# Second half of the first feed-forward moved into the expert stage's unit stream

**Trace summary.** One profiled execution on the slowest core, in us unless ns is written; L12 is line 12 of the kernel. 1 busy time (PEld: TensorE's weight loads), 2 busy tenths in 40 slices (PEclk: granted clock), 3 DMA queues, 4 the chain that ended last, 5 costly groups with the idle time before them and its releaser, 6 DMA issues. The chain is left out here.

```text
span 3019.8 us, 44304 instructions
## 1 busy us (share of the span) xinstructions
PE 2691.5 (89%) x16052; PEld 1822.0 (60%) x16052; DVE 1895.8 (63%) x3722; ACT 1257.0 (42%) x2745; POOL 722.2 (24%) x654
## 2 busy tenths in 40 slices
PE   8979999878777778889899999898999999899998
PEld 6668868323233333345555555697866677678876
DVE  7966568666766766976666655565566744554432
ACT  5622232434434443555555554454335355322221
POOL 0221110444444435434334344100000000100000
PEclk9999999989998899999999999999999999999999
DMA  4120022999999999999999999654321112222231
GB/s 154 67 86 4 33 97 92 403 419 405 405 405 377 395 407 421 409 401 420 419 419 414 420 419 419 235 167 150 126 98 57 56 63 67 84 98 91 90 129 47
DMA packets 126708, 714.72 MB, mean 237 GB/s; under 512 B 14024, under 2 KB 16968, under 8 KB 58952
## 3 DMA queue, kind: packets, MB, share of 16 engines
q0 software_dynamic: 73728, 536.90, 43.2%
q1 hardware_dynamic: 51656, 173.37, 16.4%
q10 hardware_dynamic: 1152, 2.10, 0.2%
HBM read 707.07 MB, written 7.86 MB: 237 GB/s over the span
## 5 line engine op out<-in xcount | busy, mean ns | idle before, releaser
L2096 POOL DMA_INDIRECT uv_rows<-in_peer_uv,expert_ids x384 | 448.4, 1168 | 461.8 <-PE expert_total L2178 266.2
L2178 PE MATMUL expert_total<-uv_rows,h 128*128 128x512 f32 x768 | 360.5, 607 | 51.5 <-ACT h L2320 51.2
L2155 PE MATMUL expert_total<-uv_rows,h 128*128 128x512 f32 x768 | 355.3, 605 | 36.8 <-ACT h L2310 35.7
L2576 DVE CUSTOM_DVE_ANT_0 uv_rows<-uv_rows,h_tok 128x1024 f32<-128x1024 f32 x192 | 234.0, 1226 | 187.1 <-DMA uv_rows<-in_peer_uv,expert_ids 187.1
L2582 DVE CUSTOM_DVE_ANT_0 uv_rows<-uv_rows,h_tok 128x1024 f32<-128x1024 f32 x192 | 232.7, 1224 | 146.7 <-DMA uv_rows<-in_peer_uv,expert_ids 143.3
L2155 PEld LDWEIGHTS expert_total<-uv_rows,h 128*128 128x128 f32 x768 | 140.1, 190 | 249.0 <-issue 144.0
L2178 PEld LDWEIGHTS expert_total<-uv_rows,h 128*128 128x128 f32 x768 | 137.4, 191 | 236.2 <-issue 120.3
L397 DVE TENSOR_TENSOR ffn_in_w_lo<-ffn_in_w,ffn_in_w_hi 128x1024 fp32r<-128x1024 f32 x86 | 107.0, 1244 | 145.3 <-ACT ffn_in_w_hi L347 137.6
L2305 ACT ACTIVATE uv_rows<-uv_rows 128x1 f32<-128x1 f32 x256 | 51.8, 202 | 326.3 <-DVE uv_rows L2576 322.5
L2155 PE MATMUL expert_total<-uv_spare,h 128*128 128x512 f32 x128 | 90.0, 842 | 103.2 <-ACT h L2310 103.2
L2316 ACT ACTIVATE uv_rows<-uv_rows 128x1 f32<-128x1 f32 x256 | 51.6, 202 | 311.6 <-DVE uv_rows L2582 307.6
(11 more groups left out here) (573 smaller groups left out, 6730.0 us busy)
## 6 DMA issues: line engine op xcount, KB each, us to landing
ffn_in_w<-in_ffn_w_in SPq DMA_DIRECT2D x86, 512.0 KB, 3.5
mix_w<-in_w_in SPq DMA_DIRECT2D x39, 512.0 KB, 3.5
ffn_half_w<-in_ffn_w_in SPq DMA_DIRECT2D x30, 512.0 KB
ffn_out_w<-in_ffn_w_out SPq DMA_DIRECT2D x7, 1408.0 KB, 6.3
last_w<-in_ffn_w_out SPq DMA_DIRECT2D x7, 1408.0 KB, 6.3
w_in<-in_w_in SPq DMA_DIRECT2D x19, 512.0 KB, 3.5
wq_w<-in_peer_wq SPq DMA_DIRECT2D x15, 512.0 KB, 3.4
uv_rows<-in_ffn_w_in SPq DMA_DIRECT2D x14, 512.0 KB
```

Source lines behind the costliest of these rows:

```text
L2096: nc.gpsimd.indirect_dma_start(out=uv[first + j].rearrange("p a d -> p (a d)"), out_offset=None, in_=uv_tab, in_offset=bass.IndirectOffset ...
L2155: mm = nc.tensor.matmul(total[:, t % 2, half], diag[:, b], v[b][:, half * T:(half + 1) * T], start=False, stop=False)
L2178: mm = nc.tensor.matmul(total[:, t % 2, half], diag[:, b], v[b][:, half * T:(half + 1) * T], start=False, stop=False)
L2576: a.tensor_tensor_reduce(out=u[b], in0=u[b], in1=h_tok[:, t], scale=1.0, scalar=0.0, op0=ALU.mult, op1=ALU.add, accum_out=dot[:, b:b + 1]) ...
```

**Starting point.**

| what | before |
|---|---|
| time, median of 3 | 3020.64 us (3017.14 to 3030.09) |
| profiled execution | 3021.67 us, span 3019.8 us |
| granted TensorE clock over the span | 0.965 |
| busy: TensorE / VectorE / ScalarE | 2691.5 (89%) / 1895.8 (63%) / 1257.0 (42%) us |
| expert tiles 2 and 3, 1690 to 1886 us of them | DMA share 1.00, 419 GB/s |
| behind the tiles, 1900 to 1950 us | TensorE busy 47.59 us, clock 1.00, 173 GB/s |
| second half, first matmul to last | 1950.26 to 2169.99 us |

**Computes.**

```python
def peer_ffn(h, wq, keys, u_tab, v_tab):          # per token: 8 heads x 16 experts
    ...
        ug = jnp.take(u_tab, idx, axis=0)
        act = jax.nn.gelu(jnp.einsum('td,thkd->thk', xb, ug).astype(jnp.float32), approximate=False)
        vg = jnp.take(v_tab, idx, axis=0)
        return jnp.einsum('thk,thkd->td', (gate * act).astype(xb.dtype), vg)

def _swiglu(x, w_in, w_out):                      # w_in 1024 x 5632, w_out 2816 x 1024
    gate, up = jnp.split(x @ w_in, 2, axis=-1)
    return (jax.nn.silu(gate) * up) @ w_out

def second_block(...):
        x = x + 0.5 * _swiglu(_rmsnorm(x, n1_g[l]), ffn1_w_in[l], ffn1_w_out[l])
        h = _rmsnorm(x, n2_g[l])
        ... = jnp.split(h @ w_in[l], split_points, axis=-1)
        ...
```

**Modification.**

`second_half_ffn` goes. The list of units doubles: the second 256 tokens follow the first as units 68 to 135 of the same stream, with the same functions `high_unit` (cast), `low_unit` (subtract), `ffn_unit` (matmuls) and `take_ffn` (evacuation). The split weights have three places (PARTS) where the expert stage had two. The raw weights have two places while the tiles run (RAW, three before) and four after that, the further two in the rows of the first gather group (`uv_spare`), once its last slot is used. The second half uses four PSUM banks in turn, the first half two. For `mixer_in` one weight block is split ahead and not two.

```diff
-RAW = 3
+RAW, PARTS = 2, 3
...
-UNITS1 = ([(0, n, 0, KD) for n in range(2 * KF)] + [(1, n, k, min(KD, KF - k)) for n in range(KD) for k in range(0, KF, KD)]
-          + [(0, 0, 0, AHEAD_REST)])
+UNITS_OF = [(0, n, 0, KD) for n in range(2 * KF)] + [(1, n, k, min(KD, KF - k)) for n in range(KD) for k in range(0, KF, KD)]
+N_UNITS, N_BLOCKS = len(UNITS_OF), 2 * KF + KD
+UNITS1 = [(half, *unit) for half in range(2) for unit in UNITS_OF]
 IN_TILES = N_UNITS - 8
+PLACE = [j % RAW if j < IN_TILES else j % (2 * RAW) for j in range(2 * N_UNITS)]
+PLACE_BEFORE = [max((i for i in range(j) if PLACE[i] == PLACE[j]), default=None) for j in range(2 * N_UNITS)]
...
-        f_hi, f_lo = held("ffn_half_w_hi", SLOT, KD, P), held("ffn_half_w_lo", SLOT, KD, P)
+        f_hi, f_lo = sb("ffn_half_w_hi", PARTS, KD, P, dt=F32R), sb("ffn_half_w_lo", PARTS, KD, P, dt=F32R)
...
-        f_raw = [f_raw_two[:, 0], f_raw_two[:, 1], uv_late[:, 2, 1].rearrange("p (k n) -> p k n", n=P)]
+        f_raw = [rows[:, j].rearrange("p (k n) -> p k n", n=P) for rows in (uv_late[:, 2], uv_spare) for j in range(2)]
+        following = Ahead(f_rstd[:, 0:HALF].rearrange("p (k n) -> p k n", n=P), *kept, next_w, 1)
...
         def ffn_bank(n):
+            if n >= N_BLOCKS and n % 4 >= 2:
+                return total[:, 0, n % 2, 0:HALF]
             return scores[:, 8 + 4 * (n % 2):10 + 4 * (n % 2)].rearrange("p a n -> p (a n)")
+
+        def bank_free(n):
+            return n - (1 if n < N_BLOCKS + 2 else 3)
...
-            for j, (_, _, _, count) in enumerate(UNITS1):
-                if j >= RAW:
-                    sp.wait_ge(f_parted, j - RAW + 1)
-                sp.dma_start(f_raw[j % RAW][:, 0:count], unit_source(j)).then_inc(f_in[j % RAW], 16)
+            for j in range(len(UNITS1)):
+                if j == IN_TILES + RAW:
+                    sp.wait_ge(used, GROUPS + T - GROUPS + 1)
+                if PLACE_BEFORE[j] is not None:
+                    sp.wait_ge(f_parted, PLACE_BEFORE[j] + 1)
+                sp.dma_start(f_raw[PLACE[j]][:, 0:UNITS1[j][4]], unit_source(j)).then_inc(f_in[PLACE[j]], 16)
+            sp.wait_ge(f_own, 3 * KF)
+            following.bring(sp)
...
-            for j in range(IN_TILES + 5, N_UNITS):
+            for j in range(IN_TILES + 5, 2 * N_UNITS):
                 ffn_unit(j)
...
             def high_unit(j):
-                count = UNITS1[j][3]
-                act.wait_ge(f_in[j % RAW], 16 * (j // RAW + 1))
-                if j >= SLOT:
-                    act.wait_ge(f_used, j - SLOT + 1)
-                nc.scalar.copy(f_hi[:, j % SLOT, 0:count], f_raw[j % RAW][:, 0:count]).then_inc(f_rounded, 1)
+                count, place = UNITS1[j][4], PLACE[j]
+                act.wait_ge(f_in[place], 16 * PLACE_TURN[j])
+                if j >= PARTS:
+                    act.wait_ge(f_used, j - PARTS + 1)
+                nc.scalar.copy(f_hi[:, j % PARTS, 0:count], f_raw[place][:, 0:count]).then_inc(f_rounded, 1)
...
-            high_unit(IN_TILES + 7)
-            high_unit(N_UNITS)
+            for j in range(IN_TILES + 7, 2 * N_UNITS):
+                high_unit(j)
+                m = j - N_UNITS - 4
+                if m >= 0 and m % 2 == 0 and m < 2 * KF:
+                    silu_ffn(KF + m // 2)
...
-            low_unit(IN_TILES + 7)
-            low_unit(N_UNITS)
-            take_ffn(late.pop(0))
-            assert not late
+            for j in range(IN_TILES + 7, 2 * N_UNITS):
+                low_unit(j)
+                if j == N_UNITS:
+                    take_ffn(late.pop(0))
+                    assert not late
+                for n, unit in enumerate(LAST_UNIT):
+                    if n >= N_BLOCKS and unit == j - PARTS:
+                        take_ffn(n)
+            for n, unit in enumerate(LAST_UNIT):
+                if unit >= 2 * N_UNITS - PARTS:
+                    take_ffn(n)
...
-        gemm(nc, "ffn1_in", w_in, KD, [x_parts], 2 * KF, Swiglu(*a, silu, product, rstd[:, HALF:T]), None, ready, ahead, HALF, RING, True)
-        gemm(nc, "ffn1_out", w_out, KF, [Operand(*a)], KD, AddTo(x, 0.5), None, ahead, following, HALF, SLOT, True)
```

More of the change, by code:

```diff
@@ L145, in __init__ @@
         self.hi, self.lo, self.src, self.weight = hi, lo, src, weight
-class Ready:
-    def __init__(self, hi, lo, n):
-        self.hi, self.lo, self.n = hi, lo, n
 class Norm:
@@ L189, in split, with gemm @@
         nc.gpsimd.tensor_tensor(self.lo, self.raw, self.hi.bitcast(F32), ALU.subtract).then_inc(self.parted, 1)
-def gemm(nc, tag, w, kt, operands, nblocks, evacuation, norm=None, early=None, following=None, width=T, slots=SLOT, written=False):
+def gemm(nc, tag, w, kt, operands, nblocks, evacuation, norm=None, early=None, following=None, width=T, slots=SLOT):
     with ExitStack() as ctx:
@@ L286, in _ @@
         def _(pe):
-            def at_hand_for(i, b):
-                pe.wait_ge(parted, RING * i + b + 1)
-                pe.wait_ge(ev.free, RING * i + b + 1)
             def products(i, b, first_turn=False):
@@ L293, in products @@
                     pe.wait_ge(ev.free, 1)
-                elif not written:
-                    at_hand_for(i, b)
+                else:
+                    pe.wait_ge(parted, RING * i + b + 1)
+                    pe.wait_ge(ev.free, RING * i + b + 1)
                 operand = operands[b % len(operands)]
@@ L299, in products @@
                 for k in range(kt):
-                    if written and k == kt - 1 and RING * i + b + 1 < nblocks:
-                        at_hand_for(i, b + 1)
                     if first_turn and b == 0 and k >= ready and (k - ready) % size == 0:
@@ L323, in _ @@
                     nc.tensor.matmul(total[:, :], norm.ones, norm.sq[:, 0], start=True, stop=True).then_inc(summed, 1)
[L324 to L331, removed]
+            with pe.Fori(1, rounds) as i:
+                for b in range(RING):
+                    products(i, b)
         @block.gpsimd
@@ L1890 @@
 HEAD_HALVES = (slice(0, PH // 2), slice(PH // 2, PH))
-AHEAD_REST = 6
-RAW = 3
+RAW, PARTS = 2, 3
 ROUTED_FIRST, SCORE_AFTER = 5, 2
@@ L1916 @@
 LATE_NEXT = {"split": 76, "square": 77, "low": 79, "sum": 81, "root": 83, "invert": 85}
-UNITS1 = ([(0, n, 0, KD) for n in range(2 * KF)] + [(1, n, k, min(KD, KF - k)) for n in range(KD) for k in range(0, KF, KD)]
-          + [(0, 0, 0, AHEAD_REST)])
-N_UNITS = len(UNITS1) - 1
+UNITS_OF = [(0, n, 0, KD) for n in range(2 * KF)] + [(1, n, k, min(KD, KF - k)) for n in range(KD) for k in range(0, KF, KD)]
+N_UNITS, N_BLOCKS = len(UNITS_OF), 2 * KF + KD
+UNITS1 = [(half, *unit) for half in range(2) for unit in UNITS_OF]
 IN_TILES = N_UNITS - 8
+PLACE = [j % RAW if j < IN_TILES else j % (2 * RAW) for j in range(2 * N_UNITS)]
+PLACE_BEFORE = [max((i for i in range(j) if PLACE[i] == PLACE[j]), default=None) for j in range(2 * N_UNITS)]
+PLACE_TURN = [PLACE[:j + 1].count(PLACE[j]) for j in range(2 * N_UNITS)]
 UNIT_TICK = [30 + 15 * j // 4 + (2 if j >= 2 * KF else 0) for j in range(IN_TILES)]
@@ L1924, with experts @@
 LOW_AT = {tick - 2: (j,) for j, tick in enumerate(UNIT_TICK)}
-LAST_UNIT = [j for j, (table, _, first, count) in enumerate(UNITS1[:N_UNITS]) if first + count == (KF if table else KD)]
+LAST_UNIT = [j for j, (_, table, _, first, count) in enumerate(UNITS1) if first + count == (KF if table else KD)]
 TAKE_AT = {UNIT_TICK[j] + 2: (n,) for n, j in enumerate(LAST_UNIT) if j < IN_TILES and UNIT_TICK[j] + 2 < 2 * SLOTS}
 SILU_AT = {UNIT_TICK[2 * m] + 2: (m,) for m in range(KF)}
-TAKEN_LATE = [n for n in range(len(LAST_UNIT)) if (n,) not in TAKE_AT.values()]
-def experts(nc, w, x, weight, keys, consts, uv_tab, norm_after, ffn_in, ffn_out, ffn_weight, keep):
+TAKEN_LATE = [n for n in range(N_BLOCKS) if (n,) not in TAKE_AT.values()]
+def experts(nc, w, x, weight, keys, consts, uv_tab, norm_after, ffn_in, ffn_out, ffn_weight, next_w, kept):
     with ExitStack() as ctx:
@@ L1949, in sb @@
             return ctx.enter_context(nc.sbuf_tensor(name, [P, *shape], dt))
-        f_rstd = keep.enter_context(nc.sbuf_tensor("ffn_rstd", [P, T], F32))
+        f_rstd = sb("ffn_rstd", T)
         with ExitStack() as routing:
@@ L1964, in experts @@
             h_tok = of("h_tok", TT, D)
-        def held(name, *shape):
-            return keep.enter_context(nc.sbuf_tensor(name, [P, *shape], F32R))
-        f_x_hi, f_x_lo = held("ffn_half_x_hi", KD, HALF), held("ffn_half_x_lo", KD, HALF)
-        f_hi, f_lo = held("ffn_half_w_hi", SLOT, KD, P), held("ffn_half_w_lo", SLOT, KD, P)
-        f_raw_two = sb("ffn_half_w", SLOT, KD, P)
+        f_x_hi, f_x_lo = sb("ffn_half_x_hi", KD, HALF, dt=F32R), sb("ffn_half_x_lo", KD, HALF, dt=F32R)
+        f_hi, f_lo = sb("ffn_half_w_hi", PARTS, KD, P, dt=F32R), sb("ffn_half_w_lo", PARTS, KD, P, dt=F32R)
         a_rest = [sb(f"ffn_half_a_{n}_rest", KF - 2, HALF, dt=F32R) for n in ("hi", "lo")]
@@ L1995, in experts @@
         ids = sb("expert_ids", 2, ID_SLOTS, dt=U32)
```

(83 more changed lines are left out.)

1 line of the change is left out of this document (removed).

**Forecast.** The prediction took TensorE to bound the second half, with 30 of 220 us not products. Less 3 us of small waits and 1 us at the next stage, 26 us saved gave 2995 us, between 2985 and 3009.

**After the run.** New time over old: 0.9904, so faster.

The change made the kernel faster: 2992.2 us, median of five runs (2987.03 to 2999.41), against 3020.64 us; the ratio is 0.9904, 95% interval 0.988 to 0.9928. The profiled execution took 2995.34 us with a span of 2993.5 us.

What follows compares the result with a forecast made beforehand.

Steps and rivals of the forecast that it cites:

- the two hand-overs: Second half's seams: 4.1 us until the new block, 4.4 us for first weights, a few more at the first call's start.
- 30 of the second half's 220 us were not products: Second half: 1584 matmuls 0.12 us apart make 190 of 220 us; the other 30 us are not products.
- the clock falls around the hand-overs: Granted clock 0.94 and 0.91 around and after the second hand-over, some 5 us more by these two stretches alone.
- TensorE bounds the second half: Second half, 1950.26 to 2170.3: TensorE sets its 220 us; after the change it runs nearly dense.
- some 17 us of causes: Second half: 4.1 and 4.4 us at one hand-over, a few more at the first, some 5 us of low clock.
- three split places, four raw places and four banks suffice: Joined second half: cast and subtraction have two units' time, about 5.8 us; four banks leave evacuation as long.
- small waits: Joined second half: 3 us expected to remain in small waits while TensorE runs nearly dense.
- the next stage starts 1 us later: Next stage's start: one weight block ahead instead of two costs perhaps 1 us; VectorE's activation splits set the pace there.
- The way to the other side: Tiles: late loads hold up ScalarE, 0.8 us at 60 units, 48 us, time 3043 us; thought unlikely, 0.04 for slower.

**Why the prediction was right, and where its account was not.**

The prediction was 2995 us (2985 to 3009), faster; measured were 2992.2 us. The second half, the feed-forward of the second 256 tokens, lost 29.77 us before the change and 0.00 after it, and that is the whole effect: TensorE now starts its 1584 matmuls 0.12 us apart at full clock. Of the loss, 20.35 us lay at the two hand-overs between program blocks, as idle time and slow matmuls, and 9.42 us in a chain between VectorE and ScalarE inside its first call, which is the product with `w_in`.

- That 30 of the second half's 220 us were not products, and that all of it lay on the path that sets the end: right. The end came 28.4 us earlier by the medians, against 29.77 us in the second half less 1.0 us at the start of the next stage.
- That the two hand-overs cost idle time (4.1 and 4.4 us seen, and a few more at the first): right. Before the change TensorE's starts show idle gaps of 1.53 and 2.34 us at the start of the first call and of 4.26, 1.95 and 4.55 us around the second, 14.6 us in all. With two stops put back into the joined stream, and nothing else, the kernel took 3010.46 us: 12.2 us of idle time and 5.1 us of slow matmuls came back.
- That the clock falls around the hand-overs and costs some 5 us: right in kind, but the 5 us were reckoned for the second hand-over alone, and there slow matmuls cost 3.9 us, as part of the low clock fell into idle time; 1.8 us more were lost at the first. What was lost at the two hand-overs beside the 14.6 us of gaps is 5.7 us (20.35 - 14.6), and there the granted clock is at its lower level: between 2112 and 2116 us it was 0.50, and 19 matmuls started in 4 us instead of 33. After the change it is 1.00 in the whole second half. The Trainium skill, "TensorE: Matmul & The Clock Gate", section "What's actually happening", calls the slow level, 1.2 GHz, the default and says that activity releases the array to 2.4 GHz; the trace agrees, with 0.50 behind the idle stretches and 1.00 in dense work.
- That TensorE bounds the second half: this step failed inside the first call. From 1996 us on the pace was set by a chain between VectorE and ScalarE, 12.79 us for four blocks against TensorE's 11.52, and 9.42 us were lost there. The prediction named some 17 us of causes for its 30 us and let the change take the rest away unnamed; that the rest went too was luck, as no term of it said why. The chain is: VectorE evacuates a gate block, ScalarE makes its Silu and only then casts the next weights, VectorE subtracts. With the Silu moved behind that cast, and nothing else changed in the kernel before, the loss there went from 9.42 to 0.13 us and the kernel took 3010.86 us. The change does the same, since its cast for a unit no longer waits for a Silu whose evacuation is still to come. Its stream would also have borne the old order: with the Silu put back ahead of the cast the second half still took 189.96 us, because VectorE's steps stand closer in written-out code (5.82 us for two units, where its hardware loop before the change took 6.40).
- A first suspicion, that ScalarE's table loads in its loop made that loss, was wrong: with 19 of the 20 gone the kernel took 3019.07 us, no different from before within its interval. The Trainium skill, "ScalarE: Activation LUTs", section "What ACT_TABLE_LOAD costs", gives 1283 ns for the load; the trace has the same 1283 ns. Without them 8.82 of the 9.42 us were still lost: the loads fell into ScalarE's idle time.
- That three split places, four raw places and four banks suffice: right, and nothing is left over in small waits, where 3 us were set aside. They are needed: with two split places the second half lost 4.36 us, with two raw places and two banks as well 17.69 us. That kernel took 3014.26 us, so joining without the room brought 0.17%; in its profiled execution some 4 us of the time lie behind the second half, where the next stage began late for a cause that stays open.
- That the next stage starts 1 us later for having one weight block ahead: right, 5.4 us of waits against 4.4.
- The way to the other side, loads landing late in the tiles for want of a third raw place: it did not come. A load took 7.8 us at the median there, with DMA full at 419 GB/s, against 18.6 us at the median (14.3 at the least) from the subtraction that frees a place to its next cast, and ScalarE waited for no load between 1272 and 1886 us.

**What to carry to other kernels.**

Count an engine's starts against its pitch, stretch by stretch, and account for the whole difference before naming causes: a recurring half microsecond (9.42 us in all here) is as large as a visible hand-over, and the profile listed only 3.6 us of it as waits. When two engines feed a third, put an instruction that waits for the other feeder behind the one that feeds the third; moving the Silu behind the cast alone gave 0.3% of the kernel. The new order pays where the feeders' chain is longer than the third engine's time, 6.40 against 5.76 us for two blocks here; at 5.82 us, which TensorE's lead covered, the same order cost nothing. Joining program blocks pays by the idle time at the seam and the slow clock behind it (about 20 us for two seams here), and only if the joined stream has places enough to run through it.

**What the runs showed of the hardware.**

With small buffers TensorE's starts were 1.76, 1.91, 1.96 and 2.01 us apart in four places; behind the last, a wait of 1.7 us, the granted clock fell (0.59 over the next 4 us), behind the other three it stayed at 1.00. Waits of about half a microsecond, one in each turn of four blocks, left it at 1.00 too. Loading 512 KB took 3.5 us at the median beside no gathers and 7.8 us beside gathers that keep DMA full, no more than a little over twice as long. VectorE's steps that depend on one another (product, product, cast, rest) took 1.69 us up to the next subtraction in written-out code and 2.07 to 2.47 us in the hardware loop, with the same durations for each instruction. In one call that has both they took 2.08 us in the loop's last turn and 1.70 us in the written-out turn behind it.
